# A decoder layer with expert retrieval: the front in three parts, expert slots spread anew

### What does this kernel compute?

```python
h = jnp.concatenate([meta, x], axis=1)                       # 528 tokens
proj = rms_norm(h, attn_norm) @ w_in                         # 1024 -> 2480
y_gdn = gdn_mixer(...)        # conv of 4 taps, gated delta rule: state runs along the tokens
y_mla = mla_mixer(...)        # causal attention, 8 heads
h = h + jnp.concatenate([y_gdn, y_mla], -1) @ w_out
# peer(): for each token
q = (rms_norm(h, ffn_norm) @ w_pq).reshape(B, L, 8, 2, 128)
s = einsum('blhpc,hpkc->blhpk', q, sub_keys)                 # 128 keys per half
sv, si = top_k(s, 16); cand = sv[..., 0, :, None] + sv[..., 1, None, :]
cv, ci = top_k(cand, 16)                                     # 8 heads x 16 experts = 128 slots
gates = softmax(cv)
hh = einsum('ped,pd->pe', expert_u[experts], xn)             # rows of 1024
out = h + einsum('pe,ped->pd', gelu(hh) * gates, expert_v[experts])
return out[:, 16:]
```

### What does the change do?

`PARTS` has three entries. `SHARE` has one entry per part; the grants of the first part are 14 slots, those of the second 144, those of the third 122, together 280 instead of 272. `scores` is sized by the tiles of the part, and `choose` runs only where a part has a second tile. `Weights` builds its plan from `PARTS`, so the weights `w_in`, `w_out` and `w_pq` are loaded three times instead of twice, and `sub_keys` as well. What the lag of one or two steps leaves over for ScalarE and TensorE is issued at the end of `score_and_choose` in the last part, which has no `choose` behind it.

```diff
-PARTS = [[0, 1, 2], [3, 4]]
+PARTS = [[0, 1], [2, 3], [4]]
...
-SHARE = {"project": 34, "delta_rule": 60, "attention": 44, "out_project": 16, "score_and_choose": 40,
-         "score_own": 14, "choose": 32}
+SHARE = [{"project": 0, "delta_rule": 0, "attention": 0, "out_project": 0, "score_and_choose": 14},
+         {"project": 22, "delta_rule": 36, "attention": 26, "out_project": 8, "score_and_choose": 20, "choose": 32},
+         {"project": 24, "delta_rule": 34, "attention": 30, "out_project": 10, "score_and_choose": 24}]
...
-                        c0 = KCOL(j) if side else P * (jj - NJ + 2)
+                        c0 = KCOL(j) if side else P * xt.index(j)
...
+        act_left, pe_left = (mix.leftover(1), mix.leftover(2)) if part == len(PARTS) - 1 else (0, 0)
...
-            mix.pe(pe, sum(pe_beats.get(k, 0) for k in range(HP, HP + 4)))
+            mix.pe(pe, sum(pe_beats.get(k, 0) for k in range(HP, HP + 4)) + pe_left)
...
-            mix.act(act, act_beats.get(HP + 2, 0) + act_beats.get(HP + 3, 0))
+            mix.act(act, act_beats.get(HP + 2, 0) + act_beats.get(HP + 3, 0) + act_left)
...
-                n = SHARE if part else dict.fromkeys(SHARE, 0)
+                n = SHARE[part]
...
-                        project(nc, dram, cst, keep, W, mix, part, spread(list(range(QC + 8)), n["project"]))
+                        project(nc, dram, cst, keep, W, mix, part, spread(list(range(QC + 4 * NJ)), n["project"]))
...
-                    scores = Tools(nc, sel).sb("scores", [P, 2, 2 * H, KEYS])
+                    xt = [j - 1 for j in PARTS[part] if j]
+                    scores = Tools(nc, sel).sb("scores", [P, len(xt), 2 * H, KEYS])
...
-                    choose(nc, cst, scores, idx, gates, mix, 2 * part + 1, spread(list(range(10)), SHARE["choose"]))
+                    if len(xt) > 1:
+                        choose(nc, cst, scores, idx, gates, mix, xt[1], spread(list(range(10)), n["choose"]))
```

More of the change, by code:

```diff
@@ L1303, in halves @@
         B, b = self.B, part * self.B
-        self.top16(dve, [self.scores[:, self.tt % 2, 2 * B * g + b + i, :] for i in range(B)],
+        self.top16(dve, [self.scores[:, 2 * B * g + b + i, :] for i in range(B)],
                    [self.left[:, i, :] for i in range(B)],
@@ L1368, in score_and_choose @@
         s = {n: t.sem("e_" + n) for n in names}
-        choice = Choice(t, cst, scores, idx, gates, xt[0])
+        choice = Choice(t, cst, scores[:, 0, :, :], idx, gates, xt[0])
         turns = [(xnT[:, 4 * g:4 * g + 4, P * i:P * (i + 1)], [xn[:, xt[i], P * (4 * g + k):P * (4 * g + k + 1)] for k in range(4)])
@@ L1431, in _ @@
                     act.wait_ge(s["sc_mm"], j + 1)
-                    act.activation(scores[:, :, j, :], bank[:, 4 + j % 2, 0:N * P].rearrange("p (a b) -> p a b", a=N),
+                    act.activation(scores[:, 0:N, j, :], bank[:, 4 + j % 2, 0:N * P].rearrange("p (a b) -> p a b", a=N),
                                    ACT.Copy).then_inc(s["sc_s"], 1)
@@ L1474, in choose @@
         t = Tools(nc, ctx)
-        choice = Choice(t, cst, scores, idx, gates, tt)
+        choice = Choice(t, cst, scores[:, 1, :, :], idx, gates, tt)
         upto = lambda a, b: sum(beats.get(k, 0) for k in range(a, b))
@@ L1515, in mix_rest @@
         ident, done = cst["ident"], mix.at["pe"]
-        assert done % BIG == 0 and set(mix.at.values()) == {done}
+        assert done % BIG == 0 and set(mix.at.values()) == {done}, (mix.at, mix.over)
         stage = t.sb("stage", [P, 2, BIG], I32)
@@ L1670, in layer @@
             W = Weights(f, dram)
-            mix = Mixing(nc, t, f, dram, cst, y, h1, idx, gates, acc, out, sum(SHARE.values()) + SHARE["choose"])
+            mix = Mixing(nc, t, f, dram, cst, y, h1, idx, gates, acc, out, sum(sum(x.values()) for x in SHARE))
             state = {"hist": f.sb("hist", [P, QC, CONV - 1]), "cw": f.sb("conv_cols", [P, QC * CONV]),
@@ L1687, in layer @@
                         delta_rule(nc, dram, cst, keep, mix, part, spread(steps, n["delta_rule"]))
-                    steps = [(k, jj) for jj in range(NJ) for k in "prt"] + [("u", i) for i in range(2 * H)]
+                    steps = [(k, jj) for jj in range(NJ) for k in "prt"] + [("u", i) for i in range(H * sum(1 for j in PARTS[part] if j))]
                     latent_attention(nc, dram, cst, keep, mix, part, spread(steps, n["attention"]))
-                out_project(nc, dram, cst, y, h1, W, mix, part, spread(list(range(8)), n["out_project"]))
+                out_project(nc, dram, cst, y, h1, W, mix, part, spread(list(range(4 * sum(1 for j in PARTS[part] if j))), n["out_project"]))
                 with ExitStack() as sel:
-                    scores = Tools(nc, sel).sb("scores", [P, 2, 2 * H, KEYS])
+                    xt = [j - 1 for j in PARTS[part] if j]
+                    scores = Tools(nc, sel).sb("scores", [P, len(xt), 2 * H, KEYS])
                     own = part == 0
-                    steps, k = (range(13, 2 * H + 4), "score_own") if own else (range(2 * H + 4), "score_and_choose")
-                    score_and_choose(nc, dram, cst, y, scores, idx, gates, W, mix, part, spread(list(steps), SHARE[k]), own)
-                    choose(nc, cst, scores, idx, gates, mix, 2 * part + 1, spread(list(range(10)), SHARE["choose"]))
+                    steps = range(13 if own else 0, 2 * H + 4)
+                    score_and_choose(nc, dram, cst, y, scores, idx, gates, W, mix, part,
+                                     spread(list(steps), n["score_and_choose"]), own)
+                    if len(xt) > 1:
+                        choose(nc, cst, scores, idx, gates, mix, xt[1], spread(list(range(10)), n["choose"]))
         mix_rest(nc, dram, cst, mix, y, h1, idx, gates, acc, out)
```

### What did one profiled run look like?

How to read it: one execution, slowest core, us unless ns; L and a number is a source line. 1 busy time by engine, 2 the same in 40 slices (tenths; PEclk the granted TensorE clock), 3 DMA queues, 4 the chain that set the end, 5 groups by cost and what they waited for, 6 DMA issues and landing times. The chain is left out here.

```text
span 2334.3 us, 21742 instructions
## 1 busy us (share of the span) xinstructions
PE 1791.1 (77%) x6555; PEld 1071.7 (46%) x6555; DVE 1226.0 (53%) x2824; ACT 602.5 (26%) x1608; POOL 1147.3 (49%) x1058
## 2 busy tenths in 40 slices
PE   8878768885659977996798899565676667777766
PEld 6667636772227635764365576221232223222322
DVE  4256451168965436664753438895444444444443
ACT  2212222122225424323485223221111111111111
POOL 0000000015644654544575556565777777777775
PEclk9869965997879988998899999797988988889888
DMA  5300000357977986776698988788999999999997
GB/s 161 96 1 1 26 3 28 108 178 275 323 278 290 361 289 234 236 244 234 227 345 284 350 296 319 256 314 294 374 357 334 348 336 379 358 354 377 363 349 274
DMA packets 200880, 598.40 MB, mean 256 GB/s; under 512 B 19492, under 2 KB 65700, under 8 KB 200792
## 3 DMA queue, kind: packets, MB, share of 16 engines
q0 software_dynamic: 147456, 536.94, 63.0%
q1 hardware_dynamic: 52184, 59.55, 7.9%
q10 hardware_dynamic: 1152, 0.81, 0.1%
HBM read 595.13 MB, written 2.10 MB: 256 GB/s over the span
## 5 line engine op out<-in xcount | busy, mean ns | idle before, releaser
L183 POOL DMA_INDIRECT uring<-in_expert_u,idx x272 | 326.6, 1201 | 866.4 <-DVE gates L1349 510.9
L1609 PE MATMUL acc<-big_vring,big_diag 128*128 128x512 f32 x960 | 498.1, 679 | 218.4 <-ACT big_diag L1596 218.4
L233 PE MATMUL acc<-vring,diag 128*128 128x512 f32 x1088 | 537.7, 641 | 126.1 <-ACT diag L222 95.1
L1573 DVE CUSTOM_DVE_ANT_0 big_uring<-big_uring,y 128x1024 f32<-128x1024 f32 x240 | 294.2, 1227 | 377.4 <-DMA big_uring<-in_expert_u,stage 377.4
L1609 PEld LDWEIGHTS acc<-big_vring,big_diag 128*128 128x128 f32 x960 | 203.8, 218 | 512.8 <-ACT big_diag L1596 267.5
L233 PEld LDWEIGHTS acc<-vring,diag 128*128 128x128 f32 x1088 | 213.8, 205 | 380.9 <-issue 378.0
L198 DVE CUSTOM_DVE_ANT_0 uring<-uring,y 128x1024 f32<-128x1024 f32 x272 | 324.2, 1222 | 98.0 <-DMA uring<-in_expert_u,idx 95.8
L187 POOL DMA_INDIRECT vring<-in_expert_v,idx x272 | 281.6, 1035 | 124.3 <-issue 75.7
L1550 POOL DMA_INDIRECT big_uring<-in_expert_u,stage x240 | 264.1, 1100 | 90.9 <-issue 59.2
L1554 POOL DMA_INDIRECT big_vring<-in_expert_v,stage x240 | 267.3, 1114 | 74.4 <-issue 69.2
L1592 ACT ACTIVATE big_acts<-big_dots 128x4 f32<-128x4 f32 x60 | 12.3, 205 | 600.8 <-DVE big_dots L1573 600.8
(11 more groups left out here) (261 smaller groups left out, 2037.3 us busy)
## 6 DMA issues: line engine op xcount, KB each, us to landing
w_blocks<-in_w_in SPq DMA_DIRECT2D x18, 1024.0 KB, 7.6
w_blocks<-in_w_pq SPq DMA_DIRECT2D x16, 1024.0 KB, 6.7
w_blocks<-in_w_out SPq DMA_DIRECT2D x8, 1024.0 KB, 8.9
uring<-in_expert_u,idx POOLq DMA_INDIRECT x272, 6.1
vring<-in_expert_v,idx POOLq DMA_INDIRECT x272, 6.2
big_uring<-in_expert_u,stage POOLq DMA_INDIRECT x240, 6.1
big_vring<-in_expert_v,stage POOLq DMA_INDIRECT x240, 6.1
hx<-in_x SPq DMA_DIRECT2D x4, 512.0 KB, 5.7
```

Source lines behind the costliest of these rows:

```text
L183: pool.indirect_dma_start(self.uring[:, ku, :], None, self.u, row).then_inc(self.u_full[ku], 16)
L233: mm = pe.matmul(self.acc[:, a * 512:(a + 1) * 512], self.diag[:, i % DRING, :], self.vring[:, k, a * 512:(a + 1) * 512], start=False, sto ...
L1573: dve.tensor_tensor_reduce(out=uring[:, k, :], in0=uring[:, k, :], in1=xn[:, tt, :], scale=1.0, scalar=0.0, op0=ALU.mult, op1=ALU.add, acc ...
L1609: mm = pe.matmul(acc[:, n * 512:(n + 1) * 512], diag[:, k, :], vring[:, k, n * 512:(n + 1) * 512], start=False, stop=False, skip_group_che ...
```

### What were the times without the change?

| | |
|---|---|
| time, median of three runs | 2323.6 us |
| span of the profiled execution | 2334.3 us (its own time is not listed apart from the runs above) |
| TensorE busy | 1791.1 us, 77% of the span |
| VectorE busy | 1226.0 us, 53% |
| GpSimd busy (it issues the gathers) | 1147.3 us, 49% |
| moved by DMA | 598.40 MB, mean 256 GB/s |
| of it by the gathers | 536.94 MB, 147456 packets |
| first gather starts | 511.3 us |
| last gather of the mixed slots starts | 1598.3 us |

### What did the forecast say?

TensorE was taken to bound the second part, transfers only the last stage. A front near 1660 us plus 708 us gave a span of 2345 to 2370 us, the time about 10 less: 2347 us, range 2295 to 2385.

### Faster or slower?

Change in run time: +5.6%.

| | before | after |
|---|---|---|
| time, median of four runs | 2321.1 us (2317.5 to 2324.5) | 2455.4 us (2447.8 to 2460.1) |
| ratio | 1 | 1.0556, 95% interval 1.0512 to 1.0601 |
| span of the profiled execution | 2334.3 us | 2457.2 us |
| first gather | 511.3 us | 339.2 us |
| last stage begins | 1610.0 us | 1758.4 us |

The kernel is 5.6% slower. The gathers start 172 us earlier and the last stage is 25.5 us shorter, but it begins 148.4 us later: 148.4 - 25.5 = 122.9 us, the difference of the spans. By the medians the loss is 134.3 us: the profiled execution of before took 2334.3 us, some 13 more than the median of its runs, so the stretches of before are a little long. The last stage is taken here from the first copy of indices into its `stage` buffer.

The account below looks back on a forecast made before the run.

Parts of the forecast that it names:

- Its reason: Whole front: the same TensorE work and more must be done, so earlier gathers don't help; front near 1660 us against 1602.
- The failed step: Third part: one tile at about 310 us without slots, plus 122 slots at 1.57 us each, 191 us.
- 1.57 us for each of its slots: Second and third parts: price of a slot, from the old second part's 765 us, 460 us without slots, and 194 slots.
- The forecast of 500 us for the third part: Third part: its tile's about 310 us and its slots' 191 us, some 500 us together.
- The stretch from the first gather to the second part: End of the first part: its own slots, up to the second part, take 50 us.
- 636 + 145 = 781 us: Second part: 636 us with 112 slots, then 145 us for its choosing stage, as the 142.0 us of before.
- The last stage: After the front: 232 slots at 3.05 us each, 708 us, 24 us less than before.
- the sum's own 2369 us: Whole kernel: the stretches added up, front near 1660 us plus last stage 708 us; span written as 2345 to 2370 us.
- the cross-check: Whole front: counting TensorE work and idle time alone, it ends at about 1637 us.
- 460 us without slots: Old second part: estimated time of its two tiles without slots, two thirds and some of the first part's 511 us.
- the prediction's other side: Second and third parts: slots fall into waits, 580 and 450 us, front near 1560, time about 2260 us; chance of faster 0.27.
- The third pass of the weights: Front: the change adds a third pass over the weights; no size was given for it.

Follow-up runs that it names:

- the bare kernel: Kernel before, its two parts kept, with only 16 slots in front, in the last scoring stage, and 496 in the last stage: 2663.4 us, one run.
- the three-part kernel with 16 slots: Kernel after, its three parts kept, with only 16 slots in front, in the last scoring stage, and 496 in the last stage: 2797.0 us, one run.
- four parts: Kernel after with its tiles cut as [0, 1], [2], [3], [4] and only 16 slots in front, in the last scoring stage: 2905.8 us, one run.

### Why the kernel became slower, and why the prediction fell short

A slot is the work on one chosen expert for each of a tile's 128 tokens, a part is a pass of some tiles through the layer, and the front is all parts together, up to the last stage, which runs the slots that are left. Stretches are cut at the load of `x` that opens a part.

The prediction had the direction, and it was right that gathering earlier saves nothing while the front takes as long as it does. It missed the size: it forecast 2347 us with a range up to 2385, and 2455.4 us were measured. Its reason, that the front has to do the same TensorE work and more, covers less than a third of the delay: of the 148 us by which the front ends later, 41 are TensorE work (1291.0 to 1332.2 us) and 107 idle time (319 to 426).

**The main cause is the cost of having a third part at all.** With only 16 slots left in the front, three parts finish the front 105 us later than two (1325.6 against 1220.3 us), and splitting one more part of two tiles into two parts of one costs 105 us again (571 us become 335 + 341). With the slots in, the front ends 148 us later; if the two add up, about seven tenths of it are there before the other slots are mixed.

Of the 105 us of that second split 38 are TensorE work and 67 idle time. The work grows because the matmuls over a tile's tokens keep their number when they get half the columns, and a record of 128 columns took 298 ns where one of 256 took 380. The idle time is 25 us more at the start of the attention, which waits as long for one tile as for two; 26 us of waits for blocks of weights, against none; 13 at the start of the scoring; and 8 for its projected queries. The seams between parts give 16 us back: TensorE stood idle 94.0 us after a part of two tiles and 39 after a part of one. The same waits grew between the two kernels with all their slots: at the start of the attention from 37.5 to 64.5 us, for blocks of weights from 0.8 to 24.0, at the start of the scoring from 15.1 to 34.8, at the opening of the parts, now three, from 20.6 to 39.2.

**The rest of the 148 us is slots.** In the old front 256 slots beyond the bare kernel's 16 cost 390 us, 1.52 each; in the new one 264 cost 433 us, 1.64 each. The eight more explain 12 us and the higher price about 31, of which 20 are in the third part: its 106 slots beyond the 16 cost 181 us, 1.71 each. There the last 48 cost 2.3 us each against 1.2 for the 58 before them. A better spread was not found: with those 48 run in the last stage the kernel took 2482.6 us, with 24 of the 122 moved into the choosing stage 2473.7 us.

**The failed step: "one tile, about 310 us without slots", and 1.57 us for each of its slots.** No row stood behind the 310, and the fixed work per part, which the prediction names, was given no term of its own. The part of one tile took 335 and 341 us where it had no slots at all; the third part took 386 us with 16 slots in its scoring, which cost about 39 there (127 us against 88), so it is worth about 347 us, 37 more than forecast. Its 122 slots, forecast at 191 us, cost the other 220 us, 1.8 each. The forecast of 500 us for the third part thus stands against 567.

**Smaller misses.** The stretch from the first gather to the second part was put at 50 us and took 59 (339 to 398); with the first gather at 339 us and not 330 that makes 18 us. The second part and its choosing stage were put at 636 + 145 = 781 us and took 793. The last stage was put at 708 us and took 699. Together: 18 + 12 + 67 = 97 us late in the front, 9 early at the end, 88 against the sum's own 2369 us. The forecast of 2347 lay lower than that sum, between it and the cross-check below, and took 10 us off for the profiled execution; that of the kernel after (2457.2 us) was no longer than its other runs.

**Where it came close, two errors cancelled.** The second part's 636 us against 642 measured is in part luck. Its 460 us without slots were called two thirds and some of the 511 us of the first part, but they are nine tenths; between the same marks (377 to 854 us of the three-part kernel with 16 slots) it is 477. The slots were too dear: 165 us for 112, 1.47 each. And the 1.57 itself divided by 194 slots, where the 728 matmul records, four to a slot, are 182, as some slots granted in the stretch reach TensorE in the next one; by these it would have been 1.68.

**The cross-check misled.** Counting TensorE work and idle time gave a front of 1637 us, 35 more than before. That leaves no room for idle time to grow, and it grew by 107: over the three parts it is 135, 151 and 139 us, 426 in all, over the two of before 170 and 149, 319 in all. For the same reason the prediction's other side, in which slots fall into waits of the sparser parts (580 us for the second part, 450 for the third), did not come.

**The third pass of the weights** was named but not priced. With seven eighths of its bytes taken away the kernel ran in 2425.5 us, 30 us less, of which 24 in the third part. With hardly any gathers on the way a block of 1 MB took 5.1 to 5.5 us from issue to landing (the medians of the kernel of three parts), with up to two blocks on the way. By the Trainium skill, "SBUF — State Buffer", section "The DMA setup-cost knee", a transfer of 1 MiB lands at some 330 to 340 GB/s, which would be an estimated 3.1 us. The trace has more, and more again beside the gathers of the third part, where 1 MB takes the time in the last column:

```profile
w_blocks<-in_w_pq SPq DMA_DIRECT2D x8, 1024.0 KB, 14.2
w_blocks<-in_w_in SPq DMA_DIRECT2D x7, 1024.0 KB, 14.7
w_blocks<-in_w_out SPq DMA_DIRECT2D x4, 1024.0 KB, 10.3
```

**What stays open.** With 16 slots in the front, the last stage of the kernels of three and of four parts took 1469 us, that of two parts 1441 for the same 496 slots (one run each); this has no explanation here. That the cost of a part and the price of the slots add up is an assumption. Other spreads of the slots over the three parts were not tried.

### What carries over to other kernels?

Cutting a phase into more passes so that a background stream can start earlier pays only if that stream's start bounds the end; here the front's own length decided, and a start 172 us earlier came with a front that was 148 us longer and a last stage that was 25 us shorter. Price a pass by running it bare, or fit its fixed share from two parts of different sizes, before dividing a time by the number of tiles: waits at the start of a phase, the streaming of the weights and matmuls of fewer columns did not divide, while the seams nearly did (94.0 us after two tiles, 39 after one). And price background work at the margin: the same slot cost 1.2, 2.3 and 3.0 us depending on what stood beside it.

### What did the runs show that was not expected?

The layer's own TensorE work gets cheaper when slots are mixed into its attention. In the kernel of three parts with 16 slots the second part with its choosing stage has 387.2 us of TensorE work, none of it for slots. With its slots it has 553.1 + 88.3 = 641.4 us, of which the slots' own matmuls are 297.1, which leaves 344.3 us, 43 less, for the same matmuls. Of these 43 us 37 are in the attention and output projection (124.3 to 87.2); the other stages differ by 8 us or less. That is the stretch in which the granted clock was lowest without slots, 0.63, nearer the lower of the two levels of 1.2 and 2.4 GHz, with TensorE busy 124 of 168 us:

```profile
612.00:780.00 168.00, 124.31 (x441) 92.90 (x442) 48.64 (x116) 35.89 (x99) 0.00 (x0) 0.63 0.13 44
```

With the slots the clock there was 0.85, with TensorE busy 162 of 197 us, and records of one shape got shorter: the product of `V` and `probsT` took 287 ns in place of 432, that of `kT` and `qT` with 384 columns 532 in place of 928. The granted clock fits this; no run changed it alone.

The same giving back makes the middle slots of the third part cheap. Between 16 and 74 slots their own matmuls add 114 us and the tile's own fall by 35; idle time falls by 10, and 70 us remain, 1.2 a slot. Between 74 and 122 slots their matmuls add 84 us, the tile's own rise by 4 and idle time by 23: 111 us, 2.3 a slot.
